# A two-layer decoder trunk with its layer loop written out in the program

### What is the reference?

```python
for l in range(DEPTH):                     # DEPTH = 2
    xn = rmsnorm(x, g_mix[l])
    z = xn @ w_in[l]
    ...                                    # attention, pooling, spatial gate -> merged
    x = x + merged @ w_out[l]
    x = x + memory_cross_attention(rmsnorm(x, g_cross[l]), rmsnorm(mem, g_mem[l]), w_xq[l], w_xkv[l], w_xo[l])
    x = x + peer_ffn(rmsnorm(x, g_ffn[l]), w_pq[l], sub_keys[l], peer_u[l], peer_v[l])
return rmsnorm(x, g_final)

def blk(args):                             # peer_ffn, for 128 tokens: 8 heads x 16 experts each
    xb, ib, gb = args
    ub = peer_u[ib]
    a = jax.nn.gelu(jnp.einsum('td,ted->te', xb, ub), approximate=False)
    vb = peer_v[ib]
    return jnp.einsum('te,ted->td', a * gb, vb)
```

### What does the change do?

In every engine's program the loop over the layers becomes a Python loop, so that the body stands in the program twice, with the layer number as a constant in addresses and in wait values. The loops over token blocks and pairs of heads stay loops. The core of the diff, without the blank lines that it drops at the head of the file:

```diff
@@ -351,10 +335,10 @@
             e.dma_start(x[:, :, :], x_in.rearrange("a (b p) d -> p (a b) d", p=P)).then_inc(x_in_s, 16)
 
             def load_params(l, a, b, landed):
-                e.dma_start(params[:, a:b], params_in[ds(l, 1), :, a:b].rearrange("a p n -> p (a n)")) \
+                e.dma_start(params[:, a:b], params_in[l, :, a:b]) \
                     .then_inc(landed, 16)
 
-            with e.Fori(0, L) as l:
+            for l in range(L):
 
                 e.wait_ge(params_free, l + 1)
 
@@ -365,18 +349,15 @@
                     e.wait_ge(w_lo_ready, l * SPLITS + (SPLITS + PIECES * max(k - 1, 0)))
                     if k == 0:
 
-                        e.dma_start(panels[:, 0, 0:PANEL // 2], stream[ds(l * PANELS, 1), :, 0:PANEL // 2]
-                                    .rearrange("a p n -> p (a n)")).then_inc(half_panel_in, 16)
-                        e.dma_start(panels[:, 0, PANEL // 2:PANEL], stream[ds(l * PANELS, 1), :, PANEL // 2:PANEL]
-                                    .rearrange("a p n -> p (a n)")).then_inc(panel_in[0], 16)
+                        e.dma_start(panels[:, 0, 0:PANEL // 2], stream[l * PANELS, :, 0:PANEL // 2]).then_inc(half_panel_in, 16)
+                        e.dma_start(panels[:, 0, PANEL // 2:PANEL], stream[l * PANELS, :, PANEL // 2:PANEL]).then_inc(panel_in[0], 16)
                         continue
-                    e.dma_start(panels[:, k % PSLOTS, :], stream[ds(l * PANELS + k, 1)]
-                                .rearrange("a p n -> p (a n)")).then_inc(panel_in[k % PSLOTS], 16)
+                    e.dma_start(panels[:, k % PSLOTS, :], stream[l * PANELS + k]).then_inc(panel_in[k % PSLOTS], 16)
                     if k == 1:
                         load_params(l, GAIN_COLS, PARAM_COLS, params_in_s)
                     if k == V_PANEL:
 
-                        e.dma_start(keys, keys_in[ds(l, 1)].rearrange("a p n -> p (a n)")).then_inc(keys_in_s, 16)
+                        e.dma_start(keys, keys_in[l]).then_inc(keys_in_s, 16)
                     if k == BRANCH_PANEL - 1:
 
                         e.wait_ge(att_done, l * 6 + 4)
@@ -1185,7 +1166,7 @@
                 top_pairs(0)
                 rests(l, PQ_PANEL + 2, 2, 4)
                 top_pairs_second(0)
-                e.tensor_copy(base[:, :], const("expert_base")[:, ds(l, 1)])
+                e.tensor_copy(base[:, :], const("expert_base")[:, l:l + 1])
                 rests(l, PQ_PANEL + 2, 4, 6)
                 top_lookup()
                 rests(l, PQ_PANEL + 2, 6, 7)
```

### Where does the old version spend its time?

The page is one execution under the profiler, slowest core; times in us unless marked ns, Lnnn a source line. Parts: engine busy times, 40 slices in busy tenths (PEclk is TensorE's granted clock), DMA queues, the critical chain, the costliest instruction groups (busy, mean ns, idle before and its releaser), DMA issues.

```text
span 2080.2 us, 25530 instructions
## 1 busy us (share of the span) xinstructions
PE 1712.8 (82%) x6336; PEld 1035.8 (50%) x6336; DVE 1407.8 (68%) x3153; ACT 906.2 (44%) x2237; POOL 640.2 (31%) x529
## 2 busy tenths in 40 slices
PE   8999999977777777777699999998777777777775
PEld 6887988732222232223277879886322322322222
DVE  5578646766766776776566785467677667767766
ACT  5565555433333334334355655454433333433332
POOL 0000000345454455555200000003454554545452
PEclk9999999999999999999999999999999999999999
DMA  7444443799999999999944435347999999999996
GB/s 277 163 182 162 165 180 127 279 422 422 422 422 422 409 414 422 422 422 422 414 158 166 173 143 204 131 154 301 421 422 422 422 422 400 423 422 422 422 422 282
DMA packets 85120, 670.99 MB, mean 323 GB/s; under 512 B 9904, under 2 KB 10032, under 8 KB 11312
## 3 DMA queue, kind: packets, MB, share of 16 engines
q0 software_dynamic: 73728, 536.90, 62.3%
q1 hardware_dynamic: 11168, 132.12, 17.1%
q10 hardware_dynamic: 144, 0.98, 0.1%
HBM read 668.92 MB, written 1.05 MB: 322 GB/s over the span
## 4 chain that ended last, share of the span: by engine, by line
PE 42%; DMA 32%; DVE 12%; issue 7%; ACT 4%; DVEq 2%; ACTq 1%; POOL 1%; POOLq 0%; PEldq 0%; SPq 0%
DMA arena<-experts,expert 31%; PE pair L709 8%; DVE arena L1215 7%; PE mm L441 7%; PE mm L444 7%; PE mm L445 7%; PE mm L467 3%; PE mm L471 3%; PE mm L472 3%; ACT arena L1534 1%; DVE top_ix L849 1%; POOL arena L1569 1%; ACT weight L1528 1%; PE mm L659 1%; PE pair L637 1%
## 5 line engine op out<-in xcount | busy, mean ns | idle before, releaser
L709 PE MATMUL pair<-arena 128*128 128x512 f32 x2048 | 950.6, 610 | 317.5 <-ACT arena L1534 317.2
L1215 DVE CUSTOM_DVE_ANT_0 arena<-arena 128x1024 f32<-128x1024 f32 x512 | 627.7, 1226 | 338.3 <-DMA arena<-experts,expert 300.7
L1569 POOL DMA_INDIRECT arena<-experts,expert x512 | 627.3, 1225 | 708.0 <-PE pair L709 553.7
L709 PEld LDWEIGHTS pair<-arena 128*128 128x128 f32 x2048 | 373.0, 191 | 893.7 <-ACT arena L1534 516.7
L736 DVE TENSOR_TENSOR w_lo<-panels,w_hi 128x512 fp32r<-128x512 f32 x464 | 313.0, 690 | 199.0 <-ACT w_hi L1280 195.4
L1280 ACT ACTIVATE w_hi<-panels 128x512 fp32r<-128x512 f32 x464 | 290.2, 631 | 277.1 <-PE mm L441 203.8
L1524 ACT ACTIVATE gelu<-dots 128x2 f32<-128x2 f32 x256 | 52.1, 204 | 741.5 <-DVE dots L1215 741.4
L1546 POOL TENSOR_TENSOR rstd<-var,half 128x2 f32<-128x2 f32 (+2 forms) x13 | 12.8, 982 | 724.2 <-DVE var L728 448.1
L441 PE MATMUL mm<-w_hi,act_hi 128*128 128x512 f32 x512 | 204.2, 399 | 0.0
L444 PE MATMUL mm<-w_lo,act_hi 128*128 128x512 f32 x512 | 201.3, 393 | 0.0
L445 PE MATMUL mm<-w_hi,act_lo 128*128 128x512 f32 x512 | 201.2, 393 | 0.0
(11 more groups left out here) (177 smaller groups left out, 1540.8 us busy)
## 6 DMA issues: line engine op xcount, KB each, us to landing
panels<-stream SPq DMA_DIRECT2D x56, 2048.0 KB, 7.7
arena<-experts,expert POOLq DMA_INDIRECT x512, 12.0
panels<-stream SPq DMA_DIRECT2D x4, 1024.0 KB, 6.8
params<-params_in SPq DMA_DIRECT2D x2, 1728.0 KB, 17.9
arena<-mem_in SPq DMA_DIRECT2D x2, 1024.0 KB, 9.8
arena<-keys_in SPq DMA_DIRECT2D x2, 1024.0 KB, 9.7
x<-x_in SPq DMA_DIRECT2D x1, 1024.0 KB, 5.3
out<-xn SPq DMA_DIRECT2D x2, 512.0 KB, 2.7
```

Source lines behind the costliest of these rows:

```text
L709: ins = e.matmul(pair[:, h * BW:(h + 1) * BW], diag[:, j % SLOTS, :], tiles[j % SLOTS][:, D + h * BW:D + (h + 1) * BW], start=False, stop= ...
L1215: ins = e.tensor_tensor_reduce(products, x_now, tiles[j % SLOTS][:, 0:D], 1.0, 0.0, ALU.mult, ALU.add, dots[:, s, j:j + 1])
L1569: e.indirect_dma_start(tiles[j % SLOTS], None, experts, bass.IndirectOffsetOnAxis(expert[:, s, j:j + 1], 0)) \
```

### What were the times without the change?

| | before |
|---|---|
| time, median of 3 runs | 2082.53 us |
| span of the profiled execution | 2080.2 us |
| TensorE busy (matmul) | 1712.8 us, 82% |
| VectorE busy | 1407.8 us, 68% |
| ScalarE busy | 906.2 us, 44% |
| GpSimd busy | 640.2 us, 31% |
| DMA | 670.99 MB, mean 323 GB/s |
| instructions | 25530 |
| code read through the two instruction queues | 0.66 MB and 0.33 MB |

### What happened to the run time?

Change in run time: -0.31%.

The changed kernel took 2076.51 us (median of 8 runs, 2069.2 to 2082.46), the kernel before 2082.78 us (8 runs, 2077.79 to 2089.2). The ratio is 0.9969, with a 95% interval of 0.9954 to 0.9983: 6.3 us less by the medians, 3.5 to 9.6 us by the interval.

The account below looks back on a forecast made before the run. Bounds were taken as unchanged: DMA engines in the expert stage, TensorE in the dense stage. From 2082.5 us, 5 us for the jump and 3 us for constants gave 2074.5, predicted as 2075 us, range 2065 to 2084.

Parts of the forecast that it names:

- The first term: Layer boundary: without the jump back, VectorE's idle time before its square falls from 6.11 to 0.55 us; 5 us counted.
- The second term: Dense stages: constants replacing register arithmetic ahead of waits shorten late VectorE and ScalarE releases to TensorE; 1 to 5 us, 3 counted.
- The way to the slower side: Second layer's new code: three fetch stops of 6 us, about 2095 us; chance of slower by over 0.5%: 0.07.
- The expert stage: Expert loops: unchanged, DMA share 1.01 at 420 GB/s; register arithmetic stays and shorter issue hides behind transfers.

### Why was the prediction right in its time and its main term, and too high in its second?

**What caused the gain.** The main cause is shown: the jump back to the top of the layer loop, on VectorE, on the path between the first layer's last addition and the second layer's first product. Before the change VectorE stood for 6.11 us between that addition and its next instruction; written out, 0.42 us. The stretch from the addition to the first split weight of the second layer fell from 10.05 to 4.58 us, that is by 5.47 us, and the timed gain is 6.3 us (interval 3.5 to 9.6) of 2083. With VectorE's loop alone put back into the changed kernel the gain was gone (2083.82 us against 2083.25 for the kernel before). With VectorE's loop alone written out in the kernel before, under half of it came (2080.23 us, ratio 0.9988, interval 0.9979 to 0.9997), since ScalarE and TensorE then stood at their own jumps for 6.29 and 3.98 us.

**The first term held.** This step of the prediction said that the jump back stalls VectorE and that written out the boundary looks like the end of the kernel, where the loop falls through; it counted 5 us. It measured 5.47. The prediction left open what VectorE did in those 6 us. The kernel with the loop, its registers and its branch intact but with the closing branch announced at the head of the body stood only 1.35 us there (ratio 0.9976, interval 0.9967 to 0.9986), and seven packets of the instruction queues moved around the jump before, against one after. So it was the wait for code. Little of it was the transfer: in the kernel with VectorE's jump alone, the packet took 0.31 us and began 4.25 us after VectorE's last work. The Trainium skill, "Runtime: NRT & Kernel Launch", section "Instruction fetch mechanics", says that prefetch is sequential and that a taken branch to a target outside the current window forces a DMA fetch before execution goes on; the traces agree, at 6.1 to 6.3 us a jump for VectorE and ScalarE and 4.0 us for TensorE. They agree on the other half as well: in 560 us of the first expert stage, with its inner loops jumping back all the time, no instruction packet was moved. No run wrote those loops out.

**The second term was too high.** This step of the prediction said that constants in place of register arithmetic ahead of waits would release TensorE earlier in the dense stages, and counted 3 us. Most of the 2241 register instructions that went were hidden: the second to the sixth panel take 54.40 us with and without them, TensorE busy throughout, and in the two dense stretches of 395 and 400 us TensorE's idle time came to 25.9 us before and 27.5 us after. A small saving does show. From the ninth to the twenty-ninth panel, where no further drop of the clock disturbs the comparison, it was 268.2 to 268.8 us in four layers with registers and 268.0 and 267.9 us in the two of the changed kernel, that is some 0.5 us a layer, or 1 us in all. Its steadiest part is from the twenty-fourth panel on, 73.1 us in each of those four layers against 72.7 us in both of these. A kernel without the jump that kept the register additions of TensorE (1074) and VectorE (696) took 4.67 us across the boundary against 4.58, and 2078.64 us in all. Its ratio of 0.9978 has an interval of 0.9969 to 0.9987, which overlaps the changed kernel's 0.9954 to 0.9983, so the timed runs do not settle this term.

**A cost that was not foreseen.** The table load that moved from the head of the layer to the seventh panel took back about what the constants saved. ScalarE stands there for 1.28 us in front of an exponential while TensorE waits, and the panel took 19.46 us in place of 18.55 in the second layer. In the kernel that kept its registers it took 18.55 us in the layer without the load and 19.67 us in the layer with it. In the changed kernel's first layer it was 21.09 us, with the clock at half for 3.4 us.

**What was missing on the faster side.** The clock. While TensorE stood for 4.00 and then 4.48 us at the boundary, its granted clock fell to 0.50, the 1.2 GHz level, and stayed there for 10.2 us; the first products of the second layer then took 0.43 us each instead of 0.23. After the change TensorE stood for 1.47 and 1.54 us, and the clock stayed at 1.00. That is 2.23 us over the first panel. The time at half clock went with TensorE's idle time through all six kernels: 10.2 us with 8.48 and 8.68 us of it, 6.8 with 5.45, 3.4 with 3.72 and 3.09, none with 3.01. These are single executions, and 3.09 us against 3.01 is too small a difference to say that the change always keeps the clock up there. The direction is borne out; the size of this part in the timed gain is not. The mean granted clock of the timed runs does not give it either: its median was 0.986 before and 0.990 after, but 0.989 with VectorE's loop alone put back, which was as slow as the kernel before. The Trainium skill, "TensorE: Matmul & The Clock Gate", Part 1 ("What's actually happening"), calls the throttled state the default, which activity releases; the traces agree.

**The sum.** The forecast added 5 and 3 us to 8. The profiled executions show 5.5 us at the boundary, 2.2 us in the panel behind it and about 1 us from constants, less 0.9 us a layer for the table load: some 6.9 us, an estimate from single executions, against 6.3 us timed. The forecast of 2075 us lay 1.5 us from the 2076.51 us measured, and part of that nearness is luck, since the clock made up for what the second term lacked.

**The way to the slower side did not come.** The prediction's rival was that the second copy of the body, code that had not run before, would stop the engines where it had to be brought in. Straight code came in without a stall that the traces show, in fewer packets than before (36 and 26 against 40 and 40). From the second panel on, the second layer's panels took what the first layer's did within 0.1 us each, but for the seventh, which was 1.6 us shorter.

**The expert stage** stayed at a DMA share of 1.01, as forecast: between the 33rd and the 65th tile it took 79.53 us before and 79.54 after.

### What carries over to other kernels?

Read a loop's price where it jumps back: compare the idle time before an instruction at the top of a long body with that before the same instruction where the loop falls through, and look whether instruction packets land there. Here the long body of a layer cost 6 us at its jump back on VectorE and on ScalarE and 4 us on TensorE. The engines pay side by side, so the last one on the path sets the price, and TensorE's clock can fall meanwhile. Register additions ahead of waits cost nothing where TensorE was busy throughout, and about half a microsecond a layer in the later panels. Look also at where ScalarE's table loads stand after such a change, as one moved onto the path here. Where writing the loop out would be too long, announcing the closing branch gave back most of the same time (1.35 us of idle time in place of 6.11).

### What did the runs show of the hardware that was not expected?

- A stall of VectorE alone lowers TensorE's clock. With VectorE's loop alone put back, TensorE waited 1.47 and 7.21 us and its clock stood at 0.50 for 10.2 us, as in the kernel before. There most of the drop fell into the wait itself, so that the next panel took 10.20 us and not 11.05.
- The engines stand for different times at the same jump: 6.11 to 6.31 us on VectorE, 6.29 on ScalarE, 3.98 to 4.00 on TensorE.
- The time at a jump is mostly not transfer. With VectorE's jump alone in the program, an instruction packet of 0.31 us began 4.25 us after VectorE's last work, and VectorE went on 2.07 us after it had begun.
- Writing a loop out can move table loads. There were 83 before and after, but the one at the head of each layer, off the path, came to stand in the seventh panel, on the path, where it cost 0.9 us.
- Register additions ahead of waits are wholly hidden where TensorE is busy throughout: it executed 1074 of them in the kernel before and 516 after, with the same 54.40 us for five panels.
